# Hybrid decoder trunk on eight cores: the last four turned chunks of the scan are copied by VectorE instead of ScalarE

## The diff under test

The chunks 12 to 15 join `by_vector`. ACT's twelve ACTIVATEs of L892 per layer for them are gone. DVE gets four products in their place: those of chunks 12, 13 and 14 after its scan and ahead of the key copy, that of chunk 15 behind the key copy and ahead of its first service of the attention. PE's waits for these banks now go to DVE's signal `yv_ok`. Code that copies out on DVE becomes a function `out`. Nothing else moves, and PE's, POOL's and SP's orders stay as they are.

```diff
-        by_vector = (1, 3, 5, 7, 9, 11)
+        by_vector = (1, 3, 5, 7, 9, 11, 12, 13, 14, 15)
...
                 if n == 6:
-                    on.wait_ge(*yb_ok.at(l, 14))
+                    on.wait_ge(*yv_ok.at(l, 14))
...
                     if p == 2:
-                        on.wait_ge(*yb_ok.at(l, 15))
+                        on.wait_ge(*yv_ok.at(l, 15))
...
                         pv(p)
-                        on.wait_ge(*yb_ok.at(l, 13))
+                        on.wait_ge(*yv_ok.at(l, 13))
...
             def ssd(l):
-                for c in range(19):
+                for c in range(18):
...
             def attention(l):
-                probs(l, 2)
-                for j in range(3):
-                    out(l, 15, j)
-                for p in range(3, len(P)):
+                for p in range(2, len(P)):
                     probs(l, p)
...
                     if c - 4 in by_vector:
-                        on.wait_ge(*y_turn.at(l, c - 4))
-                        dve.tensor_tensor(out=yT[:, 2 * S_LEN:5 * S_LEN].rearrange("p (j t) -> p j t", j=3)[:, :, (c - 4) * 128:(c - 3) * 128],
-                                          in0=ps[turn_bank(c - 4)][:, 0:384].rearrange("p (j t) -> p j t", j=3),
-                                          in1=vec[:, l * NV + V_SNG:l * NV + V_SNG + 3].unsqueeze(2).to_broadcast([128, 3, 128]),
-                                          op=ALU.mult).then_inc(*yv_ok.did(l, c - 4))
+                        out(l, c - 4)
...
+                for c in (12, 13, 14):
+                    out(l, c)
+
+            def out(l, c):
+                on.wait_ge(*y_turn.at(l, c))
+                dve.tensor_tensor(out=yT[:, 2 * S_LEN:5 * S_LEN].rearrange("p (j t) -> p j t", j=3)[:, :, c * 128:(c + 1) * 128],
+                                  in0=ps[turn_bank(c)][:, 0:384].rearrange("p (j t) -> p j t", j=3),
+                                  in1=vec[:, l * NV + V_SNG:l * NV + V_SNG + 3].unsqueeze(2).to_broadcast([128, 3, 128]),
+                                  op=ALU.mult).then_inc(*yv_ok.did(l, c))
...
                             first(l, x)
+                    if p == 0:
+                        out(l, 15)
                 finish(23)
```

## The computation

```python
DEPTH, SEQ, SSD_CHUNK = 2, 2048, 128        # 16 chunks in each layer
y = ssd_chunked(xh, dt, a, bh, ch) + xh * d_skip[:, None]
g = (y * silu(s_z)).reshape(b, s, SSD_GROUPS, D_SSD // SSD_GROUPS)
y_b = rmsnorm(g, norm_g, SSD_NORM_EPS)      # the change: who multiplies by norm_g
...
pr = softmax(where(mask, sc, -inf)); y_c = einsum('bhqk,bkhd->bqhd', pr, v) * silu(c_z)
return x + einsum('bsm,md->bsd', concatenate([y_a, y_b, y_c]), w_out)
```

## Where the time went without the edit

| | |
|---|---|
| time, median of 3 runs | 892.15 us (890.76 to 893.15) |
| the profiled execution's own time | 893.0 us |
| its span, on its slowest core (core 2) | 891.3 us (cores 886.9 to 891.3) |
| busy: PE, DVE, ACT, POOL | 799.5, 572.4, 578.0, 241.3 us |
| chain that ended last, by engine | PE 70%, DVE 8%, ACT 8%, issue 6% |
| end of layer 0's scan, start of its attention | about 287 to 301.5 us |
| the same stretch of layer 1 | about 706 to 721 us |

### Its profile

The page is one execution under the profiler, slowest core; times in us unless marked ns, Lnnn a source line. Parts: engine busy times, 40 slices in busy tenths (PEclk is TensorE's granted clock), DMA queues, the critical chain, the costliest instruction groups (busy, mean ns, idle before and its releaser), DMA issues.

```text
span 891.3 us, 17259 instructions; the slowest of 8 cores (886.9 to 891.3 us)
## 1 busy us (share of the span) xinstructions
PE 799.5 (90%) x5682; PEld 431.4 (48%) x5682; DVE 572.4 (64%) x896; ACT 578.0 (65%) x1047; POOL 241.3 (27%) x265
## 2 busy tenths in 40 slices
PE   2889999999876899999999999999987698999994
PEld 0334455445444565664444445543544455666442
DVE  1488677664788356544868576766478745554486
ACT  3782387745489999993441158765458998998433
POOL 0010000057698100006610000007768610000560
PEclk9899999999979799999999999999986889999998
DMA  7993202200000593008970220320000079100046
GB/s 195 296 211 42 37 1 42 36 25 1 1 1 2 115 242 120 3 2 156 235 160 1 37 36 1 42 36 23 1 1 1 2 161 253 63 2 1 1 169 210
DMA packets 46240, 66.05 MB, mean 74 GB/s; under 512 B 5286, under 2 KB 23258, under 8 KB 46138
## 3 DMA queue, kind: packets, MB, share of 16 engines
q1 hardware_dynamic: 27290, 47.71, 17.7%
q0 software_dynamic: 18000, 16.89, 14.0%
q10 hardware_dynamic: 864, 0.35, 0.2%
HBM read 64.74 MB, written 17.45 MB: 92 GB/s over the span
## 4 chain that ended last, share of the span: by engine, by line
PE 70%; DVE 8%; ACT 8%; issue 6%; POOL 3%; SPq 2%; DMA 2%; DVEq 0%; ACTq 0%; POOLq 0%
PE psa L397 24%; PE psa L760 12%; PE psa L695 9%; PE psa L715 5%; PE psa L649 4%; PE psa L509 4%; PE psa L678 2%; SPq L1486 2%; DMA xT_sb<-xT 2%; PE psa L421 1%; ACT xn_sb L887 1%; DVE xn_sb L1238 1%; PE psa L683 1%; POOL xT_sb L1398 1%; PE psa L492 1%
## 5 line engine op out<-in xcount | busy, mean ns | idle before, releaser
L397 PE MATMUL psa<-xn_sb,ring 128*128 128x512 bf16 (+1 forms) x1112 | 247.9, 379 | 2.0 <-ACT scr_sb L837 1.9
L397 PEld LDWEIGHTS psa<-xn_sb,ring 128*128 128x128 bf16 (+1 forms) x1112 | 107.6, 98 | 129.9 <-issue 9.2
L887 ACT ACTIVATE xn_sb<-psa 128x1024 bf16<-128x1024 f32 (+2 forms) x160 | 138.4, 894 | 8.2 <-PE psa L715 3.5
L1329 POOL DMA_DIRECT2D ring<-w_in x12 | 10.7, 894 | 395.5 <-PE psa L397 244.9
L1081 DVE SCALAR_TENSOR_TENSOR scr_sb<-scr_sb,vec_sb 128x1024 f32<-128x1024 f32 x72 | 92.1, 1284 | 26.3 <-ACT scr_sb L837 21.0
L791 ACT ACTIVATE xn_sb<-xT_sb 128x512 bf16<-128x512 f32 x96 | 58.5, 627 | 77.8 <-DVE xT_sb L1293 70.7
L887 ACT ACTIVATE ring<-psa 128x1024 bf16<-128x1024 f32 (+1 forms) x80 | 71.5, 894 | 3.9 <-PE psa L715 1.5
L695 PE MATMUL psa<-xn_sb,scr_sb 128*128 128x512 bf16 (+1 forms) x240 | 68.3, 366 | 3.6 <-DVE xn_sb L1238 1.1
L695 PE MATMUL psa<-xn_sb,ring 128*128 128x512 bf16 (+1 forms) x240 | 64.3, 346 | 4.4 <-DVE xn_sb L1238 1.8
L1038 DVE SCALAR_TENSOR_TENSOR xn_sb<-xT_sb,vec_sb,scr_sb 128x512 bf16<-128x512 f32 x64 | 48.7, 821 | 30.1 <-ACT scr_sb L800 29.9
L1293 DVE TENSOR_TENSOR xT_sb<-xT_sb,psa 128x512 f32<-128x512 f32 x64 | 43.1, 682 | 33.5 <-PE psa L760 33.5
(11 more groups left out here) (190 smaller groups left out, 1514.1 us busy)
## 6 DMA issues: line engine op xcount, KB each, us to landing
xT_sb<-xT SPq DMA_DIRECT2D x64, 256.0 KB, 12.1
x1T<-xT_sb SPq DMA_DIRECT2D x32, 256.0 KB, 8.4
xT_sb<-x1T SPq DMA_DIRECT2D x32, 256.0 KB, 14.2
outT<-xT_sb SPq DMA_DIRECT2D x32, 256.0 KB, 2.8
yT_sb<-w_in SPq DMA_DIRECT2D x8, 512.0 KB, 14.2
ring<-w_in POOLq DMA_DIRECT2D x4, 1024.0 KB, 17.4
ring<-w_in POOLq DMA_DIRECT2D x4, 768.0 KB, 8.6
ring<-w_out POOLq DMA_DIRECT2D x2, 1024.0 KB, 20.5
```

Of the source, the lines that this page charges most:

```text
L397: ins = pe.matmul(ps[psi][0:m, :], lhsT=W(s, kc, c0, m), rhs=XN(tb, kc), start=kc == 0, stop=kc == 7)
L887: act.activation(out=PT(p)[:, 0:w], in_=psa[:, scores_in(p):scores_in(p) + w], func=AF.Exp, scale=scale).then_inc(*p_act.did(l, p))
```

## A guess before measuring

Bound by waits at each layer's attention entrance, through ACT's first exponentials, then PE's scores. 0.37 + 0.36 + 0 = 0.73 us per layer, 1.5 for both, from 892.15 to 890.7 us; range 888.8 to 892.8.

## Timing with the edit

The edit hardly moved the run time (-0.32%).

The changed kernel took 890.31 us (median of 20 runs), the kernel before 893.11 us (20 runs beside them). The ratio is 0.9968, with a 95% interval of 0.9959 to 0.9978: 2.9 us faster, by 2.0 to 3.7. The prediction was 1.5 us (0.17%), from 892.15 to 890.7. So the sign held, and the forecast gain is about half of the measured one; of the steps most held, one failed in layer 1, and one term was mis-sized. The ratios leave out executions in which the cores of one or both dies ran longer at a lower granted clock (2 of these 20 before, 1 of these 20 after), and since on the chip of `only12`, `only13`, `only14_15` and `before_fill4` every execution was such a one, their times are not compared, and their clock and attention are read on cores 0 to 3 alone, for `only13` not at all.

The account below looks back on a forecast made before the run.

Parts of the forecast that it names:

- Term A: Squares of chunk 15 start 0.37 us earlier per layer: 0.07 from ACT's copy out of 12, 0.30 from POOL.
- the two layers show the same 0.30 in two forms: Key copy costs POOL's chunk 15 product 0.30 us: slower in layer 0 (1.30), late start in layer 1 (0.44).
- the plain form: Layer 1's late POOL start, 0.44 us instead of 0.14, read as POOL fully blocked by DVE's key copy.
- Term B: Chunk 13's bank: scores of step 2 follow `pv(0)` after 0.42 us instead of 0.78, gaining 0.36 us per layer.
- Chunks 14 and 15: Attention entrance: PE does not wait for their copies out, so moving them off ACT gives 0.
- DVE, key copy and loads: DVE's four products (2.2 us) fit its 10.12 us idle; key copy and SP/POOL loads are wanted later: cost 0.
- Term C: TensorE's clock return around the attention entrance: between -0.36 and 0 us per layer, taken as 0.
- Theory S: Experiments' theory: the change itself brings the clock back sooner in both layers; time 2 to 4 us below before.
- Rival 1: ACT is late at the attention entrance: 3.0 us a layer, 886.1 us; partial form 1.5 a layer, 889; chance 0.12.
- Theory R: Experiments' theory: ACT's 3 us per layer count directly.
- Rival 2: Key copy does not slow POOL and clock's return stays in place: 0.2 us a layer, 891.7 us; chance 0.25.
- Rival 3: Clock stays low longer from `pv(0)` on, return 5.5 us later: 2.6 us a layer, 895.9 us; chance 0.04.

Follow-up runs that it names:

- only12: Kernel before, with only chunk 12's copy out moved to DVE, behind the key copy; 912.36 us, where the kernel before took 911.43.
- only13: Kernel before, with only chunk 13's copy out moved to DVE, behind the key copy; 910.9 us, where the kernel before took 911.43.
- only14_15: Kernel before, with only the copies out of chunks 14 and 15 moved to DVE; 913.24 us, where the kernel before took 911.43.
- before_fill4: Kernel before, plus four matmuls nobody reads in PE's gap ahead of `pv(0)`; 908.73 us, where the kernel before took 911.43.
- copy_early: Changed kernel, with the key copy put back right behind the scan, ahead of chunk 12's copy out; 0.9978 of the kernel before, 892.80 us.
- copy_late: Kernel before, with only DVE's key copy moved, behind the transposes of chunk 14; 1.0003 of the kernel before, 895.31 us.
- again: The changed kernel once more, unaltered; 0.9972 of the kernel before, 893.26 us.
- fill4: Changed kernel, plus four matmuls nobody reads in PE's gap ahead of `pv(0)`; 0.993 of the kernel before, 889.99 us against 894.54.
- fill4_shift: Changed kernel plus four unread matmuls, with POOL's layer 0 memset at chunk 11 cut into nine, shifting later POOL instructions by eight; 888.16 us, one run.

## Looking back

### Why the prediction was right, and where it was not

**Term A, squares of chunk 15, 0.37 per layer.** Right in layer 0: 0.37 to 0.44, and both halves stand as told, the key copy (POOL's product 1.31 to 0.99 and back again in `copy_early`) and ACT's copy out of 12. They are not additive in any order: `copy_late` gained nothing, `only12` 0.12, both together 0.44 on cores that began with 3.35. The part of 0.07 measured 0.12, since ACT starts 290.14 - 290.05 = 0.09 us behind POOL's product and not the 0.14 that was taken from POOL behind DVE. **Wrong in layer 1**, where it measured 0.15. The failed step is "the two layers show the same 0.30 in two forms". The late start, 0.43 instead of 0.14, had another cause: it stayed in `copy_late` and in the changed kernel, and went when POOL's program was shifted. Two equal numbers were taken for one mechanism. In layer 1 the key copy itself cost next to nothing, since the late start had let most of it pass. DVE before, core 2, layer 1:

```profile
706.80 0.68 DVE L1256 COPY ring<-scr_sb 64x2048 bf16<-64x2048 bf16 x1
```

It ends at 707.48, 0.15 us after POOL's start at 707.33, and the product takes 1.01 where it takes 0.99 without a copy. In layer 0 the two overlap for 287.81 - 287.36 = 0.45 us, and it takes 1.30. So 0.30 more of overlap costs 0.30 more, as means of all 8 cores: past the first 0.14 us POOL loses the whole overlap. The Trainium skill (SBUF — State Buffer, "SBUF: two separate sides") says that one of the two engines holds the shared port pair for a whole instruction while the other is fully blocked. The loss of one for one agrees with that, if the copy lets go of the ports 0.14 us ahead of its recorded end, which nothing here tests; the lag of layer 1 was no such block, and the prediction was wrong to call it the plain form.

**Term B, the bank of chunk 13, 0.36 per layer.** Right, a little more: 0.42 in both layers, in `only13` by itself, at the upper end (0.40) of what was given.

**Chunks 14 and 15, nothing.** Right as the clock stands: `only14_15` moved no mark. `before_fill4` and core 3 of the kernel before show the condition that the prediction did not name: where the clock is back early they cost 0.5 to 0.9 us.

**DVE, key copy and loads, nothing.** Right. No engine waits for DVE's last copies, and the key copy ends 19 us before its reader.

**Term C, the clock, taken as 0 and given -0.36 to 0 per layer: this is the term of the sum that was mis-sized.** In layer 0 it was -0.3 to -0.6 against the kernel before and 0 to +0.25 against `copy_late`, whose attention took 106.00. In layer 1 it was +1.0 to +1.4 against the kernel before (0.3 of it the two gaps of 1.04 us) and +0.6 to +1.0 against `copy_late` (105.73). The reason is in the clock's return behind `pv(0)`: in layer 1 it is 5.4 to 6.3 us on 15 of the 16 cores of the two executions with ACT's copies (before, `copy_late`), and 2.6 to 3.3 on 21 of the 24 cores of the three with DVE's (after, `again`, `copy_early`). A lead of 2.4 us in the return is worth 2.4 x 0.46 = 1.1 us by the relation below, about what the attention shows. The prediction had C scatter from core to core. The scatter is there, but the returns lie in few places, and which one a core gets goes mostly by kernel and layer, over chips and executions. By the Trainium skill (TensorE: Matmul & The Clock Gate, "Part 1: The HAM clock gate") the monitor runs freely, not in step with the kernel; the traces do not contradict this, since no core's return is at a fixed place, but the scatter did not average out to nothing. Theory S holds for layer 1, not for layer 0 (5.5 to 5.6 in `copy_late`, `again` and `copy_early`).

What brings the return forward is **open in part**. It isn't the key copy's place, since `copy_early` has it in layer 1. The low stretches tell more, if they are sorted by where they began:

| low stretch began, ahead of `pv(0)` | ACT copies out 13 (before, `copy_late`, `only12`, `only14_15`) | DVE copies out 13 (after, `again`, `copy_early`) |
|---|---|---|
| more than 7.6 us | back 5.4 to 6.3 behind it | back 5.6 to 6.0 behind it |
| 6.9 to 7.6 us | back 6.1 to 6.4, 8 of 8 | back 2.6 to 3.3, 14 of 14 |
| 1.0 to 2.0 us | back 4.8 to 5.2 | back 5.0 to 5.8 |
| 0.1 to 0.4 us, a second fall | back 3.2 to 3.3, 3 of 3 | back 3.0 to 3.3, 9 of 9 |

Three more on the left began 0.5 us ahead of `pv(0)` (back at 6.3) and 0.4 and 0.6 behind it (back at 3.9 and 4.0). In the second line the kernels part without an exception, over both layers. `only12` and `only14_15` stand on the left, so what parts them is the copy out of 13, by itself or with the others, that is term B: PE's work behind `pv(0)` is closed up by 0.42 us. `only13`, which would show it alone, has no stretch that began there and can't be read. Twelve of the 21 early returns of layer 1 are of this kind. The other nine are of the last line, and that kind needs no copy of 13 on DVE, since `only12` has it on two of four cores; in these kernels it comes with a gap of 2.8 to 2.9 us ahead of `pv(0)`, where the transposes of 13 and 14 ran at full clock. Why the falls of layer 1 lie in these two places and those of layer 0 seldom (2 of 24 with DVE's copies), no run shows.

**The sum.** The marks "out", each a mean of cores over two executions (before and `copy_late`; after and `again`), give 113.33 - 112.67 = 0.66 in layer 0 and 113.58 - 112.02 = 1.56 in layer 1, 2.2 us in all. The timed gain is 2.9 (2.0 to 3.7), so they agree within the interval. The forecast had 1.5: A too large by 0.2 in layer 1, B too small by 0.12 over both, C too small by about 0.9 by these marks, and by up to 1.5 by the timed gain.

**The rivals.** Rival 1 (ACT counts in full, 6.0 us) is refuted: ACT has 6.0 us less to do, and 2.9 came out, at most 3.7 by the interval. Its partial form (889) lies near the measured gain, but by another mechanism: `only14_15` shows that two of the four groups move nothing. Theory R falls with it. Rival 2's cause, that the key copy is not at work, holds in layer 1 alone, and its clock that stays in place does not. Rival 3 (clock low for longer, slower) did not come, though one of the prediction's signs of being wrong, a later return behind `pv(0)`, showed faintly in layer 0: PE's gap ahead of `pv(0)` did grow from 1.74, to 1.90 on core 0 in layer 0 and 2.20 on core 1 in layer 1, and the mean return came 0.1 to 0.6 us later in layer 0 and 2.4 sooner in layer 1, where 5.5 later was the rival's price.

### What to carry to other kernels

A wait of 0.2 us at the entrance of a stage was worth more than the busy time beside it (two of ACT's four groups of 0.75 us gave nothing): look at which of two engines ends last at that point, and remove both of the late ones together. Where the granted clock falls in a short gap of PE just ahead of a long busy stage, the gap can cost more than its own length. Matmuls for nobody in that gap, together with the change, gave 0.5 to 0.8%, where the change by itself gave 0.3%; but look for a second fall further on. And a small loss that looks the same in two layers is to be tested in each.

### What the runs showed of the hardware that was not expected

- **The price of a late clock.** On two cores of the changed kernel in layer 0 the attention takes 106.09 us with the clock back 5.64 us behind the scores of step 2 (core 0), and 104.62 with 2.43 (core 4), hence (106.09 - 104.62) / (5.64 - 2.43) = 0.46 us per us. The same line, drawn on to no low clock, gives 103.5, which is what `fill4` measured. Of the 48 cores and layers of the changed kernel, `again` and `copy_early`, 37 lie within 0.25 us of the line and 7 lie 0.6 us or more above it, among them those with a gap of PE or a second fall. If the attention hung on PE alone, the slope would be near 0.50, since four scores take 1.90 us at half the clock and 1.02 at full.
- **The clock's changes cluster.** The cores run up to 7 us apart from each other, and yet nearly all falls lie 7 to 8, 1 to 2 or 0.1 to 0.4 us ahead of `pv(0)`. Between kernels whose scores follow `pv(0)` 0.42 us sooner and those where they do not, the return differs by more than 3 us (2.6 to 3.3 against 6.1 to 6.4) on every core whose fall lay 6.9 to 7.6 us ahead.
- **A lag that belongs to a place in an engine's program.** POOL starts chunk 15's product in layer 1 0.43 to 0.45 us behind y2 instead of 0.14, on all cores of all kernels but `fill4_shift`, where the same instruction stands eight instructions later. ACT shows the like in `only13`, layer 1, core 0, where L920 starts at 723.46 behind an idle 0.16 that is laid to nothing ("issue"). It cost 0.28 to 0.29 us each time. What it is, the traces don't show.

```profile
723.10 0.20 ACT L915 ACTIVATE yT_sb<-yT_sb 128x2 f32<-128x2 f32 x1
723.46 0.49 ACT L920 ACTIVATE scr_sb<-psa 128x384 bf16<-128x384 f32 x1 [0.16 <-issue]
```

- **DVE against POOL.** A bf16 copy of 64x2048 within SBUF on DVE, 0.68 us, slows a float32 product of POOL that overlaps it by 0.45 us by 0.31, and one that overlaps it by 0.15 to 0.17 us by 0.01 to 0.03. DVE's copy out of PSUM, 0.55 us, beside POOL's gate product, leaves it at 0.99.
